# One stage of a block kernel: later sums for the second token half, and the first root spread ahead of the two other sums

## The chip, the cores and the metric

The kernel runs on one core of one Trainium2 chip, as one program. The metric is the device time of one execution in microseconds (us); 3064.71 us is the median of three runs.

Five engines work side by side, each through its own instructions in a fixed order: TensorE (PE; its weight loads are PEld), VectorE (DVE), ScalarE (ACT), GpSimd (POOL) and SyncE (SP), which here issues the loads and stores. An engine that reaches a wait for a semaphore stands until it is raised, and everything behind it stands as well.

## The reference, cut to what matters

The program is a mixer block, a SwiGLU block and a second layer stack over 1024 tokens of 1024 features. The change touches the seam of the first two:

```python
    y = merged @ w_out                                    # end of the mixer
    x = x + (1.0 + gt1) * rms_norm(y, post1_w[l])
    h = rms_norm(x, pre2_w[l]) * (1.0 + sc2) + sh2
    gate, up = jnp.split(h @ w_in, 2, axis=-1)            # the SwiGLU block begins
```

So two roots are wanted for each token: one of the mean of y², and one of the mean of the new x². The second is not taken from the new x: with r the first root's reciprocal and f the folded factor (1 + gt1)·post1_w, the mean of (x0 + f·r·y)² is worked out from three sums over the features, Σy², Σf²y² and Σx0·f·y, and the mean of x0². Both roots are so to be had before any residual is added.

## The kernel before

Tensors lie with features on the 128 partitions and tokens along the row: eight feature tiles of 128 x 1024. A product is taken to full float32 by splitting each operand into a high and a low part; `three` (L286 to L293) issues the three matmuls of one 128 x 128 x 512 step, high·high, low·high and high·low. "A step" of PE below is one such matmul. Weight slots are loaded raw, rounded by ACT (L274), and POOL subtracts to give the low part (L283, 128 x 1024).

The stage is one `side_by_side`: `Part`s that hold a generator for each engine. Each generator yields a planned time before each instruction, and the generators of one engine are merged by these times, once, when the program is built. The planned time is then gone: an engine has a fixed order and real semaphores. `dense` plans a pass of PE with 0.231 us a step and leaves the pauses that it is told.

`mixed` is the product with w_out. Its jobs are LATE_HALVES: output tiles 0 to 3 with both token halves (jobs n = 0 to 3), then tiles 4 to 7 for half 0 (n = 4 to 7), then tiles 4 to 7 for half 1 (n = 8 to 11): 8 k-tiles of 3 steps, 24 steps, for one half of one tile. So the first half's y is complete 96 steps before the second's; the 96 steps of half 1 are what PE has to do meanwhile. `ends[h]` is the planned end of half h.

Around it, for each job n, ACT copies y into `x1` (`mixed_sb` in the rows; L2726) and squares it into `sq` (L2731). DVE adds the square to `scaled_total` with f² (L2753; `ffn_hidden_box_sb`) and to `total` (L2755), and forms the cross product (L2776) and adds it (L2778). When a half has its sums, `statistics(h)`:

- PE sums `total` over the partitions with 4 narrow matmuls (L2789, "narrow 1"), then `scaled_total` and `cross` with 8 ("narrow 2");
- DVE scales (L2820), ACT takes the root (L2847), DVE the reciprocal (L2824), and writes it on a diagonal (L2814); PE spreads it over all partitions with a matmul by ones (L2795, "spread 0");
- DVE works out the second mean in five small instructions (L2831 to L2835), ACT takes the root, DVE the reciprocal (L2838) and the diagonal (L2814), PE spreads it ("spread 1").

`residual(h)` then runs over the eight feature tiles t: DVE multiplies y by f and spread 0 (L2871), x0 is added by DVE for even t (L2875) and by POOL for odd t (L2920); SP stores it (L2862); DVE multiplies by spread 1 (L2889, "norm"); ACT rounds the high part; the low part is made by DVE for even t (L2895) and by POOL for odd t (L2926).

`hidden` is the first four tiles of the SwiGLU block's first product, first for half 0, then for half 1, 24 steps each; a k-tile of it waits for the low part of its t. It stands on PE behind the 96 steps of half 1. Half 1's narrow matmuls and spreads stand within `hidden`'s half 0. A barrier of all engines ends the stage.

Of the kernel before, what the change touches and what calls it, by code (L numbers as in the profile page):

```python
# [159 lines left out]
def build(nc, a):  # L160
    ctx = ExitStack()
    with ctx:
# [2539 lines left out]
        with ExitStack() as scope:  # L2702
# [8 lines left out]
            x0_s, kept_x, sum_s, cross_s = (sem_again("x0_loaded"), sem_again("mix_kept"), sem_again("mix_sums"),  # L2711
                                            sem_again("mix_cross_sums"))
# [9 lines left out]
            pauses_at = lambda end: [(end + 5.0, 4.25), (end + 14.0, 4.25)]  # L2722

            def emit(e, link, m, cols, tile, src):
                n = place[(m, (0, 1) if m < 4 else (cols.start // HALF,))]
                nc.scalar.activation(x1[:, m, cols], src, ACT.Copy).then_inc(kept_x.sem, 1)  # L2726
                if n >= 2:
                    link.eng.wait_ge(*summed(n - 2))
                if n >= 6:
                    link.eng.wait_ge(*crossed(n - 2))  # L2730
                return nc.scalar.activation(sq[:, n % 2, cols] if n else total, src, ACT.Square)  # L2731
# [2673 lines left out]
```

## Time and profile before

| | us |
|---|---|
| the three runs | 3049.01, 3064.71, 3066.97 |
| profiled execution | 3044.3 |
| its span | 3042.5 |
| PE busy | 2856.5 (94%) |
| DVE busy | 1630.6 (54%) |
| ACT busy | 1069.9 (35%) |
| POOL busy | 1028.5 (34%) |

The profiled execution is 20.4 us under the median of the runs and 4.7 us under the lowest. The stage of the change lies near 1214 to 1309 us of the span; 1214.1 is where PE ends the first half's tiles. In the timeline a row is one instruction or some alike in a row, with its start, its length and, in brackets, how long the engine stood before it and what released it. A matmul's length there overlaps the next one's, so steps are read from start to start. An f32 matmul that the program issues once counts twice in a row.

### The profile page before, as it was taken

How to read it: one execution, taken by the hardware profiler on the slowest of the kernel's cores; microseconds unless marked ns; L12 is line 12 of the kernel's file. 1: busy time of each engine (PE TensorE's matmuls, PEld its weight loads, DVE VectorE, ACT ScalarE, POOL GpSimd, SP SyncE). 2: the span in 40 equal slices, each digit the busy share in tenths (PEclk: the TensorE clock that was granted, in tenths of full speed). 3: DMA queues.
4: the chain of work that ended last, by engine and by line, in shares of the span. 5: the costliest groups of instructions: out<-in, count | busy, mean ns of one | idle time of the engine just before them, and what ended most of it. 6: DMA issues, size and time to landing. Idle time of an engine off the chain costs nothing. (4 is left out here: it accounts for less than half of the span.)

```text
span 3042.5 us, 34865 instructions
## 1 busy us (share of the span) xinstructions
PE 2856.5 (94%) x14152; PEld 2173.4 (71%) x14152; DVE 1630.6 (54%) x1755; ACT 1069.9 (35%) x1479; POOL 1028.5 (34%) x557
## 2 busy tenths in 40 slices
PE   6999999999997989899999999899899998999897
PEld 5777777777775668678888788677566666776575
DVE  6362012235335465865555598543567673748647
ACT  5342221212116122423333345334344341347423
POOL 4241111214532121445445355431242331342422
PEclk9999999999998989899999999999899999999898
DMA  8111124652114343222222754312300002120021
GB/s 307 56 49 49 57 81 141 206 202 77 57 63 139 125 154 116 83 69 84 82 73 75 249 177 156 121 58 72 141 15 22 22 22 77 63 94 28 28 83 56
DMA packets 88587, 291.10 MB, mean 96 GB/s; under 512 B 9112, under 2 KB 13896, under 8 KB 87147
## 3 DMA queue, kind: packets, MB, share of 16 engines
q1 hardware_dynamic: 88428, 288.88, 28.2%
q8 instruction: 112, 1.84, 0.2%
q14 instruction: 47, 0.39, 0.0%
HBM read 224.23 MB, written 64.61 MB: 95 GB/s over the span
## 5 line engine op out<-in xcount | busy, mean ns | idle before, releaser
L283 POOL TENSOR_TENSOR w_lo_sb<-raw_w_sb,w_hi_sb 128x1024 fp32r<-128x1024 f32 x147 | 368.2, 2505 | 1144.7 <-ACT w_hi_sb L274 1144.6
L291 PE MATMUL ps<-h_hi_sb,w_hi_sb 128*128 128x512 f32 x720 | 299.2, 416 | 11.5 <-POOL w_lo_sb L283 7.2
L291 PE MATMUL ps<-h_lo_sb,w_hi_sb 128*128 128x512 f32 x720 | 287.7, 400 | 0.0
L291 PE MATMUL ps<-h_hi_sb,w_lo_sb 128*128 128x512 f32 x720 | 250.6, 400 | 0.0
L274 ACT ACTIVATE w_hi_sb<-raw_w_sb 128x1024 fp32r<-128x1024 f32 x147 | 154.9, 1054 | 202.9 <-PE ps L291 162.0
L291 PE MATMUL ps<-z_lo,w_hi_sb 128*128 128x512 f32 x512 | 207.2, 405 | 0.0
L291 PE MATMUL ps<-merged_parts_hi_sb,w_hi_sb 128*128 128x512 f32 x472 | 191.4, 405 | 13.4 <-POOL merged_parts_lo_sb L2926 8.6
L291 PE MATMUL ps<-merged_parts_lo_sb,w_hi_sb 128*128 128x512 f32 x472 | 187.2, 397 | 0.0
L291 PE MATMUL ps<-z_hi,w_hi_sb 128*128 128x512 f32 x384 | 164.7, 429 | 14.3 <-PEq L917 5.9
L291 PEld LDWEIGHTS ps<-h_hi_sb,w_hi_sb 128*128 128x128 f32 x720 | 137.7, 191 | 55.5 <-issue 13.7
L291 PE MATMUL ps<-merged_parts_hi_sb,w_lo_sb 128*128 128x512 f32 x472 | 177.3, 398 | 0.0
L291 PEld LDWEIGHTS ps<-h_hi_sb,w_lo_sb 128*128 128x128 f32 x720 | 137.6, 191 | 34.0
L291 PEld LDWEIGHTS ps<-h_lo_sb,w_hi_sb 128*128 128x128 f32 x720 | 137.8, 191 | 30.7 <-issue 1.0
L291 PE MATMUL ps<-z_hi,w_lo_sb 128*128 128x512 f32 x384 | 134.0, 403 | 0.0
L3885 PE MATMUL ps<-att_p_t_sb,vh_sb 128*128 128x512 f32 (+3 forms) x288 | 122.8, 508 | 1.6 <-ACT att_p_t_sb L4020 1.6
L3181 POOL TENSOR_TENSOR w_lo_sb<-ffn_weight_sums_sb,w_hi_sb 128x512 fp32r<-128x512 f32 x72 | 104.3, 1453 | 56.6 <-ACT w_hi_sb L3135 56.1
L291 PE MATMUL ps<-hid_hi_sb,w_hi_sb 128*128 128x512 f32 x300 | 119.1, 397 | 3.6 <-DVE hid_lo_sb L3454 3.6
L291 PE MATMUL ps<-h_hi,w_hi_sb 128*128 128x512 f32 x256 | 113.9, 445 | 7.1 <-POOL h_lo L3645 4.2
L291 PE MATMUL ps<-hid_lo_sb,w_hi_sb 128*128 128x512 f32 x300 | 119.4, 398 | 0.0
L291 PEld LDWEIGHTS ps<-z_lo,w_hi_sb 128*128 128x128 f32 x512 | 99.4, 194 | 27.4 <-issue 5.1
L291 PE MATMUL ps<-y_parts_hi_sb,w_hi_sb 128*128 128x512 f32 x224 | 96.7, 432 | 22.7 <-DVE y_parts_lo_sb L2326 8.8
L291 PE MATMUL ps<-hid_hi_sb,w_lo_sb 128*128 128x512 f32 x300 | 117.7, 392 | 0.0
(713 smaller groups left out, 6828.4 us busy)
## 6 DMA issues: line engine op xcount, KB each, us to landing
raw_w_sb<-in_w SPq DMA_DIRECT2D x229, 512.0 KB, 3.6
ada_late_sb<-in_ada SPq DMA_DIRECT2D x32, 512.0 KB, 3.6
inbox_sb<-gates_out SPq DMA_DIRECT2D x24, 512.0 KB, 4.1
ffn_hidden_out<-ffn_hidden_box_sb SPq DMA_DIRECT2D x22, 512.0 KB, 6.1
ffn_hidden_sb<-ffn_hidden_out SPq DMA_DIRECT2D x20, 512.0 KB, 5.6
ada_w<-in_ada SPq DMA_DIRECT2D x16, 512.0 KB, 12.3
gates_out<-outbox_sb SPq DMA_DIRECT2D x16, 512.0 KB, 2.6
inbox_sb<-sums_out SPq DMA_DIRECT2D x16, 512.0 KB, 4.8
```

What stands on the lines that cost most here:

```text
L274: nc.scalar.activation(w_hi[:, n % RING].rearrange("p t m -> p (t m)"), raw_w[:, n % RAW], ACT.Copy).then_inc(w_rounded.sem, 1)
L283: nc.gpsimd.tensor_tensor(w_lo[:, n % RING].rearrange("p t m -> p (t m)"), raw_w[:, n % RAW], flat_hi, ALU.subtract).then_inc(w_split.sem, 1)
L291: mm = nc.tensor.matmul(o, wt, xs, start=start and part == 0 and xs is x_hi, stop=stop and part == 1, skip_group_check=again)
L3181: nc.gpsimd.tensor_tensor(flat4(half_slot(w_lo, j)), weight_of(g, j), flat4(half_slot(w_hi, j)).bitcast(F32), ALU.subtract).then_inc(split ...
L3885: nc.tensor.matmul(ps[:, 6 + t, lo - HALF * t:HALF], v_of(u, s), pr[n % PR][:, 0:hi - lo], start=(s == 0), stop=(s == last(t))).then_inc(p ...
```

## The change

The sums of the second half's tiles n = 8 to 10 are no longer planned at their jobs' ends but from 23 us after the first half's end, 2.6 us apart. `total` is now added to ahead of `scaled_total`. Since the squares wait longer, those of n = 8 and 9 go to the half of `sq` that half 0 has left, and the cross products of half 1 use one half of the buffer of diagonals (`dg[:, 0]`). `statistics(h)` starts 4 us earlier in the plan, narrow 1 waits for `total` alone, and spread 0 comes ahead of narrow 2. The adds, norms and lows of `residual` were one walk of 2.0 us a step, each norm two steps and each low four behind its add; they are now three generators merged by time: adds from +7.4 us 1.0 us apart, norms from +15 us 1.3 us apart, lows 2.7 us behind their norms.

```diff
-            pauses_at = lambda end: [(end + 5.0, 4.25), (end + 14.0, 4.25)]
+            pauses_at = lambda end: [(end + 2.2, 1.7), (end + 5.6, 1.7), (end + 7.2, 3.4), (end + 13.0, 1.7)]
+
+            def squared(n):
+
+                if n < 4:
+                    return sq[:, n % 2] if n else total
+                return sq[:, n % 2, tokens(1 if n in (8, 9) else 0)]
...
+            def sum_at(n):
+
+                if 8 <= n < 11:
+                    return ends[0] + 23.0 + 2.6 * (n - 8)
+                return mixed.job_end[LATE_HALVES[n]] + 1.4
+
+            cross_at = lambda n: mixed.job_end[LATE_HALVES[n]] + 6.5 if n < 4 else sum_at(n) + (-0.6 if n in (7, 11) else 1.3)
...
-                        yield mixed.job_end[(m, hs)] + 1.4
+                        yield sum_at(n)
...
-                        nc.vector.scalar_tensor_tensor(scaled_total[:, cols], sq[:, n % 2, cols], f2[:, m:m + 1],
+                        nc.vector.tensor_tensor(total[:, cols], total[:, cols], squared(n), ALU.add).then_inc(sum_s.sem, 1)
+                        yield sum_at(n) + 1.2
+                        nc.vector.scalar_tensor_tensor(scaled_total[:, cols], squared(n), f2[:, m:m + 1],
                                                        scaled_total[:, cols], ALU.mult, ALU.add).then_inc(sum_s.sem, 1)
-                        nc.vector.tensor_tensor(total[:, cols], total[:, cols], sq[:, n % 2, cols], ALU.add
-                                                ).then_inc(sum_s.sem, 1)
...
-                A = ends[h] + 4.0
+                A = ends[h]
...
-                    yield A
+                    yield A + 2.2
+                    pe.wait_ge(*sum_s.at(2 * last + 1))
+                    narrow(total, 0, 2 * h).then_inc(narrow_s.sem, 1)
+                    yield A + 5.6
+                    pe.wait_ge(*diag_s.at(2 * h + 1))
+                    spread(0)
+                    yield A + 7.2
                     pe.wait_ge(*summed(last))
-                    narrow(total, 0, 2 * h).then_inc(narrow_s.sem, 1)
-                    yield A + 1.8
                     pe.wait_ge(*crossed(last))
                     narrow(scaled_total, 0, 2 * h + 1)
                     narrow(cross, 1, 2 * h + 1).then_inc(narrow_s.sem, 1)
-                    yield A + 5.5
-                    pe.wait_ge(*diag_s.at(2 * h + 1))
-                    spread(0)
-                    yield A + 9.0
+                    yield A + 13.0
                     pe.wait_ge(*diag_s.at(2 * h + 2))
                     spread(1)
...
-                    yield A + 5.4
+                    yield A + 10.7
                     dve.wait_ge(*narrow_s.at(2 * h + 2))
...
-                A = ends[h] + 12.6
-                PACE = 2.0
+                A, B = ends[h] + 7.4, ends[h] + 15.0
...
+                add_at = lambda t: A + 1.0 * t
+                norm_at = lambda t: B + 1.3 * t
```

The first place is DVE in the first half, from the first diagonal to the second. `mixed_sb` is y, `ps` a spread root, `half_stat_sb` the means and roots. Before:

```order
L2814 TENSOR_TENSOR mix_diag_sb_8320<-cst_sb_53,half_stat_sb_8321 128x512
L2831 TENSOR_TENSOR half_stat_sb_8321<-ps,half_stat_sb_8321 128x4
L2832 SCALAR_TENSOR_TENSOR half_stat_sb_8321<-ps,half_stat_sb_8321 128x4
L2833 TENSOR_TENSOR half_stat_sb_8321<-half_stat_sb_8321 128x4
L2834 SCALAR_TENSOR_TENSOR half_stat_sb_8321<-half_stat_sb_8321,fold_sb_55 128x4
L2835 TENSOR_SCALAR half_stat_sb_8321<-half_stat_sb_8321 128x4
L2753 SCALAR_TENSOR_TENSOR ffn_hidden_box_sb_8315<-mix_sq_sb_8318,mod_sb_54,ffn_hidden_box_sb_8315 128x512
L2755 TENSOR_TENSOR mix_total_sb_8319<-mix_total_sb_8319,mix_sq_sb_8318 128x512
L2838 RECIPROCAL half_stat_sb_8321<-half_stat_sb_8321 128x4
L2814 TENSOR_TENSOR mix_diag_sb_8320<-cst_sb_53,half_stat_sb_8321 128x512
L2776 SCALAR_TENSOR_TENSOR mix_sq_sb_8318<-x_again_sb_8317,fold_sb_55,mixed_sb_8316 128x512
L2778 TENSOR_TENSOR ffn_hidden_box_sb_8315<-ffn_hidden_box_sb_8315,mix_sq_sb_8318 128x512
```

Now:

```order
L2891 SCALAR_TENSOR_TENSOR mixed_sb_8316<-mixed_sb_8316,fold_sb_55,ps 128x512 x2
L2895 TENSOR_TENSOR mixed_sb_8316<-mixed_sb_8316,x_again_sb_8317 128x512
L2891 SCALAR_TENSOR_TENSOR mixed_sb_8316<-mixed_sb_8316,fold_sb_55,ps 128x512
L2851 TENSOR_TENSOR half_stat_sb_8321<-ps,half_stat_sb_8321 128x4
L2852 SCALAR_TENSOR_TENSOR half_stat_sb_8321<-ps,half_stat_sb_8321 128x4
L2853 TENSOR_TENSOR half_stat_sb_8321<-half_stat_sb_8321 128x4
L2854 SCALAR_TENSOR_TENSOR half_stat_sb_8321<-half_stat_sb_8321,fold_sb_55 128x4
L2855 TENSOR_SCALAR half_stat_sb_8321<-half_stat_sb_8321 128x4
L2891 SCALAR_TENSOR_TENSOR mixed_sb_8316<-mixed_sb_8316,fold_sb_55,ps 128x512
L2895 TENSOR_TENSOR mixed_sb_8316<-mixed_sb_8316,x_again_sb_8317 128x512
L2858 RECIPROCAL half_stat_sb_8321<-half_stat_sb_8321 128x4
L2833 TENSOR_TENSOR mix_diag_sb_8320<-cst_sb_53,half_stat_sb_8321 128x512
```

Four scalings and two adds of the residual now stand between the first and the second diagonal, most of them ahead of the small instructions (L2851 to L2855), where before there were two sums behind these.

The second place is PE between narrow 1 and narrow 2 of the first half (L291 is the product's steps). Before:

```order
L2789 MATMUL ps<-cst_sb_53,mix_total_sb_8319 128x1 x4
L291 MATMUL ps<-merged_parts_hi_sb_8312,w_hi_sb_50 128x512
L291 MATMUL ps<-merged_parts_lo_sb_8313,w_hi_sb_50 128x512
L291 MATMUL ps<-merged_parts_hi_sb_8312,w_lo_sb_51 128x512
L291 MATMUL ps<-merged_parts_hi_sb_8312,w_hi_sb_50 128x512
L291 MATMUL ps<-merged_parts_lo_sb_8313,w_hi_sb_50 128x512
L291 MATMUL ps<-merged_parts_hi_sb_8312,w_lo_sb_51 128x512
L2789 MATMUL ps<-cst_sb_53,ffn_hidden_box_sb_8315 128x1 x8
L2795 MATMUL ps<-mix_diag_sb_8320,cst_sb_53 128x512
```

Now:

```order
L2807 MATMUL ps<-cst_sb_53,mix_total_sb_8319 128x1 x4
L291 MATMUL ps<-merged_parts_hi_sb_8312,w_hi_sb_50 128x512
L291 MATMUL ps<-merged_parts_lo_sb_8313,w_hi_sb_50 128x512
L291 MATMUL ps<-merged_parts_hi_sb_8312,w_lo_sb_51 128x512
L291 MATMUL ps<-merged_parts_hi_sb_8312,w_hi_sb_50 128x512
L291 MATMUL ps<-merged_parts_lo_sb_8313,w_hi_sb_50 128x512
L291 MATMUL ps<-merged_parts_hi_sb_8312,w_lo_sb_51 128x512
L2813 MATMUL ps<-mix_diag_sb_8320,cst_sb_53 128x512
L2807 MATMUL ps<-cst_sb_53,ffn_hidden_box_sb_8315 128x1 x8
L291 MATMUL ps<-merged_parts_hi_sb_8312,w_hi_sb_50 128x512
```

Narrow 1 now stands behind 12 steps of half 1 in place of 18. Spread 0 is ahead of narrow 2, and spread 1 comes after nine more steps, after 27 of half 1 in all, where before it came after 39.

The third place is DVE at the end of the second half's sums. Before:

```order
L2753 SCALAR_TENSOR_TENSOR ffn_hidden_box_sb_8315<-mix_sq_sb_8318,mod_sb_54,ffn_hidden_box_sb_8315 128x512
L2755 TENSOR_TENSOR mix_total_sb_8319<-mix_total_sb_8319,mix_sq_sb_8318 128x512
L2871 SCALAR_TENSOR_TENSOR mixed_sb_8316<-mixed_sb_8316,fold_sb_55,ps 128x512
L2889 SCALAR_TENSOR_TENSOR half_scaled_sb_8322<-mixed_sb_8316,fold_sb_55,ps 128x512
L2776 SCALAR_TENSOR_TENSOR mix_sq_sb_8318<-x_again_sb_8317,fold_sb_55,mixed_sb_8316 128x512
L2778 TENSOR_TENSOR ffn_hidden_box_sb_8315<-ffn_hidden_box_sb_8315,mix_sq_sb_8318 128x512
L2889 SCALAR_TENSOR_TENSOR half_scaled_sb_8322<-mixed_sb_8316,fold_sb_55,ps 128x512
L2895 SCALAR_TENSOR_TENSOR merged_parts_lo_sb_8313<-half_scaled_sb_8322,mod_sb_54,merged_parts_hi_sb_8312 128x512
L2889 SCALAR_TENSOR_TENSOR half_scaled_sb_8322<-mixed_sb_8316,fold_sb_55,ps 128x512
L2753 SCALAR_TENSOR_TENSOR ffn_hidden_box_sb_8315<-mix_sq_sb_8318,mod_sb_54,ffn_hidden_box_sb_8315 128x512
L2755 TENSOR_TENSOR mix_total_sb_8319<-mix_total_sb_8319,mix_sq_sb_8318 128x512
L2895 SCALAR_TENSOR_TENSOR merged_parts_lo_sb_8313<-half_scaled_sb_8322,mod_sb_54,merged_parts_hi_sb_8312 128x512
```

Now:

```order
L2765 TENSOR_TENSOR mix_total_sb_8319<-mix_total_sb_8319,mix_sq_sb_8318 128x512
L2911 SCALAR_TENSOR_TENSOR half_scaled_sb_8322<-mixed_sb_8316,fold_sb_55,ps 128x512
L2767 SCALAR_TENSOR_TENSOR ffn_hidden_box_sb_8315<-mix_sq_sb_8318,mod_sb_54,ffn_hidden_box_sb_8315 128x512
L2791 SCALAR_TENSOR_TENSOR mix_diag_sb_8320<-x_again_sb_8317,fold_sb_55,mixed_sb_8316 128x512
L2796 TENSOR_TENSOR ffn_hidden_box_sb_8315<-ffn_hidden_box_sb_8315,mix_diag_sb_8320 128x512
L2919 SCALAR_TENSOR_TENSOR merged_parts_lo_sb_8313<-half_scaled_sb_8322,mod_sb_54,merged_parts_hi_sb_8312 128x512
L2765 TENSOR_TENSOR mix_total_sb_8319<-mix_total_sb_8319,mix_sq_sb_8318 128x512
L2767 SCALAR_TENSOR_TENSOR ffn_hidden_box_sb_8315<-mix_sq_sb_8318,mod_sb_54,ffn_hidden_box_sb_8315 128x512
L2791 SCALAR_TENSOR_TENSOR mix_diag_sb_8320<-x_again_sb_8317,fold_sb_55,mixed_sb_8316 128x512
L2796 TENSOR_TENSOR ffn_hidden_box_sb_8315<-ffn_hidden_box_sb_8315,mix_diag_sb_8320 128x512
L2765 TENSOR_TENSOR mix_total_sb_8319<-mix_total_sb_8319,mix_sq_sb_8318 128x512
L2767 SCALAR_TENSOR_TENSOR ffn_hidden_box_sb_8315<-mix_sq_sb_8318,mod_sb_54,ffn_hidden_box_sb_8315 128x512
```

Before, the sums were spread among scalings and norms, and the last low part came behind the last total. Now the sums of n = 8 to 11 stand one behind the other, behind all but one of the norms (L2911), with the last low part (L2919) among them; the last total comes after four more instructions. On PE narrow 1 of half 1, which needs that total, now stands behind four k-tiles of `hidden`, before behind six.

## Rows read from the trace of the kernel before

**Rows 1.** Windows by stretch: length, busy of each engine (instructions), clock.

```profile
1225.00:1245.00 20.00, 17.02 (x71) 12.75 (x69) 19.73 (x28) 6.36 (x11) 7.59 (x6) 1.00 0.40 122
1245.00:1265.00 20.00, 12.31 (x38) 8.88 (x38) 19.40 (x20) 8.73 (x14) 11.66 (x7) 0.57 0.28 89
1265.00:1310.00 45.00, 43.26 (x185) 33.64 (x186) 23.00 (x37) 17.48 (x24) 17.89 (x11) 1.00 0.24 85
```

**Rows 2.** Timeline of PE, first half: start, length, instruction, idle before.

```profile
1218.29 0.95 PE L2789 MATMUL ps<-cst_sb,mix_total_sb 128*128 128x1 f32 x8
...
1220.58 1.84 PE L2789 MATMUL ps<-cst_sb,ffn_hidden_box_sb 128*128 128x1 f32 x16
...
1223.46 0.40 PE L291 MATMUL ps<-merged_parts_lo_sb,w_hi_sb 128*128 128x512 f32 x1
1223.69 0.40 PE L291 MATMUL ps<-merged_parts_hi_sb,w_lo_sb 128*128 128x512 f32 x1
...
1227.63 1.13 PE L2795 MATMUL ps<-mix_diag_sb,cst_sb 128*128 128x512 f32 x2 [0.73 <-DVE mix_diag_sb L2814]
```

**Rows 3.** Timeline of PE, from the first hidden tile on.

```profile
1245.24 0.50 PE L291 MATMUL ps<-merged_parts_hi_sb,w_hi_sb 128*128 128x512 f32 x1 [2.48 <-POOL merged_parts_lo_sb L2926]
...
1254.15 0.80 PE L291 MATMUL ps<-merged_parts_hi_sb,w_hi_sb 128*128 128x512 f32 x1 [5.53 <-POOL merged_parts_lo_sb L2926]
...
1259.12 1.70 PE L2789 MATMUL ps<-cst_sb,mix_total_sb 128*128 128x1 f32 x8
...
1266.40 0.79 PE L291 MATMUL ps<-merged_parts_hi_sb,w_hi_sb 128*128 128x512 f32 x1
...
1307.49 0.40 PE L291 MATMUL ps<-merged_parts_hi_sb,w_lo_sb 128*128 128x512 f32 x1
```

**Rows 4.** Timeline of DVE, 1216 to 1259.

```profile
1216.08 0.68 DVE L2755 TENSOR_TENSOR mix_total_sb<-mix_total_sb,mix_sq_sb 128x512 f32<-128x512 f32 x1
...
1219.92 0.69 DVE L2814 TENSOR_TENSOR mix_diag_sb<-cst_sb,half_stat_sb 128x512 f32<-128x512 f32 x1
...
1222.85 0.16 DVE L2833 TENSOR_TENSOR half_stat_sb<-half_stat_sb 128x4 f32<-128x4 f32 x1
1223.04 2.25 DVE L2834 SCALAR_TENSOR_TENSOR half_stat_sb<-half_stat_sb,fold_sb 128x4 f32<-128x4 f32 x1
...
1228.88 0.74 DVE L2871 SCALAR_TENSOR_TENSOR mixed_sb<-mixed_sb,fold_sb,ps 128x512 f32<-128x512 f32 x1
1229.66 0.69 DVE L2875 TENSOR_TENSOR mixed_sb<-mixed_sb,x_again_sb 128x512 f32<-128x512 f32 x1
...
1257.73 0.68 DVE L2755 TENSOR_TENSOR mix_total_sb<-mix_total_sb,mix_sq_sb 128x512 f32<-128x512 f32 x1
1258.33 2.85 DVE L2895 SCALAR_TENSOR_TENSOR merged_parts_lo_sb<-half_scaled_sb,mod_sb,merged_parts_hi_sb 128x512 fp32r<-128x512 f32 x1
```

**Rows 5.** Windows up to and behind the last total.

```profile
1228.88:1258.33 29.45, 19.95 (x74) 14.41 (x73) 29.18 (x34) 12.72 (x20) 14.99 (x10) 0.81 0.33 107
1258.33:1262.90 4.57, 4.15 (x15) 3.54 (x14) 4.54 (x3) 0.89 (x2) 3.99 (x2) 0.50 0.27 56
```

**Rows 6.** Lines of DVE, 1228.9 to 1264: busy us, mean ns.

```profile
L2895 DVE SCALAR_TENSOR_TENSOR merged_parts_lo_sb<-half_scaled_sb,mod_sb,merged_parts_hi_sb 128x512 fp32r<-128x512 f32 x4 | 7.1, 1784 | 0.0
L2889 DVE SCALAR_TENSOR_TENSOR half_scaled_sb<-mixed_sb,fold_sb,ps 128x512 f32<-128x512 f32 x8 | 5.9, 736 | 0.0
...
L2753 DVE SCALAR_TENSOR_TENSOR ffn_hidden_box_sb<-mix_sq_sb,mod_sb,ffn_hidden_box_sb 128x512 f32<-128x512 f32 x3 | 4.3, 1445 | 0.1
```

**Rows 7.** Timeline of POOL, 1242 to 1249.

```profile
1242.69 1.27 POOL L2920 TENSOR_TENSOR mixed_sb<-mixed_sb,x_again_sb 128x512 f32<-128x512 f32 x1 [3.94 <-DVE mixed_sb L2871]
...
1246.69 2.58 POOL L283 TENSOR_TENSOR w_lo_sb<-raw_w_sb,w_hi_sb 128x1024 fp32r<-128x1024 f32 x1 [1.50 <-ACT w_hi_sb L274]
```

**Rows 8.** Windows at an early short pause of PE.

```profile
180.00:185.00 5.00, 3.30 (x38) 2.64 (x36) 5.00 (x3) 1.91 (x1) 4.28 (x4) 1.00 0.34 105
185.00:190.00 5.00, 5.00 (x32) 4.17 (x31) 3.63 (x7) 0.00 (x0) 2.71 (x4) 0.66 0.00 0
```

More of the change, by code:

```diff
@@ L2727, in emit @@
                 if n >= 2:
[L2728 to L2731, printed above, removed]
+                    link.eng.wait_ge(*(summed(n - 2) if n < 8 else crossed(n - 2) if n < 10 else summed(n - 4)))
+                return nc.scalar.activation(squared(n), src, ACT.Square)
             def merged_there(k, h):
@@ L2762, in on_dve @@
                     for n, (m, hs) in enumerate(LATE_HALVES):
-                        yield mixed.job_end[(m, hs)] + (8.0 if n < 4 else 2.7)
+                        yield cross_at(n)
                         cols = slice(hs[0] * HALF, (hs[-1] + 1) * HALF)
@@ new lines, in adds @@
+                def adds(dve):
+                    for t in range(8):
+                        yield add_at(t)
+                        if t == 0:
+                            dve.wait_ge(*spread_s.at(2 * h + 1))
+                            dve.wait_ge(*crossed(place[(7, (h,))]))
+                        nc.vector.scalar_tensor_tensor(x1[:, t, cols], x1[:, t, cols], fold[:, 8 + t:9 + t],
+                                                       ps[:, 2 * h], ALU.mult, ALU.mult).then_inc(app_s.sem, 1)
+                        if t % 2 == 0:
+                            dve.wait_ge(*app_s.at(8 * h + t + 1))
+                            nc.vector.tensor_tensor(x1[:, t, cols], x1[:, t, cols], x0[:, t, cols], ALU.add
+                                                    ).then_inc(res_dve.sem, 1)
@@ new lines, in norms @@
+                def norms(dve):
+                    for t in range(8):
+                        yield norm_at(t)
+                        n = 8 * h + t
+                        if t == 0:
+                            dve.wait_ge(*spread_s.at(2 * h + 2))
+                        dve.wait_ge(*added(t))
+                        if n >= 4:
+                            if t % 2:
+                                dve.wait_ge(*lo_pool_s.at((n - 4) // 2 + 1))
+                            else:
+                                dve.wait_ge(*lo_dve_s.at((n - 4) // 2 + 1))
+                        nc.vector.scalar_tensor_tensor(tmp[:, n % 4], x1[:, t, cols], fold[:, 16 + t:17 + t],
+                                                       ps[:, 2 * h + 1], ALU.mult, ALU.mult).then_inc(scaled_s.sem, 1)
@@ new lines, in lows @@
+                def lows(dve):
+                    for t in range(0, 8, 2):
+                        yield norm_at(t) + 2.7
+                        n = 8 * h + t
+                        dve.wait_ge(*hi_s.at(n + 1))
+                        nc.vector.scalar_tensor_tensor(H[1][:, t, cols], tmp[:, n % 4], mod[:, 24 + t:25 + t],
+                                                       H[0][:, t, cols].bitcast(F32), ALU.add, ALU.subtract
+                                                       ).then_inc(lo_dve_s.sem, 1)
@@ L2899, in on_act @@
+                def on_dve(dve, link):
+                    return ordered(adds(dve), norms(dve), lows(dve))
                 def on_act(act, link):
                     for t in range(8):
-                        yield A + PACE * (t + 2) + 1.6
+                        yield norm_at(t) + 0.8
                         n = 8 * h + t
```

92 lines of the change are left out of this document (34 added, 58 removed).

## The prediction

> **What bounds the kernel now.** I read the windows by stretch first, then the timelines of PE and DVE, then the lines of DVE. The whole span says little: PE is busy in nearly all of it. Stage by stage it differs. From 1225 to 1265 DVE is busy 39.1 of 40 us, while PE has only 17.0 and then 12.3 of 20, the latter at a granted clock of 0.57; from 1265 on PE is busy 43.3 of 45 at full clock [rows 1]. So DVE sets the pace up to 1265 and PE after it.
>
> In PE's timeline [rows 2, 3] the reader is to see how DVE's work stops PE. Spread 1 waits only 0.73 us for its diagonal, but the first half of `hidden` waits 2.48 and 5.53 us for low parts, and after the second wait the steps stay slow until 1266.4. Narrow 1 of half 1 begins at 1259.1, some 0.8 us after the last total, whose row starts at 1257.73 [rows 4]. From there on everything is a chain: 1307.49 is PE's last step, and its end, a step later, is taken as the stage's end, 1307.7. A barrier follows, so what the stage loses or gains passes on one for one.
>
> The third thing to see is why DVE is slow. The stretch from the first residual scaling to the last total takes 29.45 us [rows 5]. In it 33 instructions begin: 24 scalings and multiply-adds and 9 additions. Alone, one of the first kind starts 0.66 us after the last (its row is some 0.74 long and overlaps), an addition 0.61, and an addition that needs the instruction just ahead 0.12 later: 1228.88 to 1229.66 is 0.78 [rows 4]. That makes 24 x 0.66 + 9 x 0.61 + 6 x 0.12 = 22.0 us. So 7.4 us are lost. The lines of DVE show where: the norms, which read a PSUM bank, take 736 ns each, the low parts and the sums with two operands in SBUF 1784 and 1445 [rows 6]. The long ones stand beside POOL: its weight subtraction at 1246.69 takes 2.58 us, and its residual adds 1.27 [rows 7].
>
> **The change, term by term.** The count of instructions stays: the same sums, scalings, narrow matmuls and steps are only placed otherwise, so each term is a wait.
>
> *First half's statistics.* PE ends the first half's tiles at 1214.1. Narrow 1 now comes 12 steps later, not 18; a step is 0.233 us [rows 2]: 1216.9. The last total ended at 1216.8 before [rows 4] and now goes ahead of its multiply-add, 0.7 us earlier, so no wait. From narrow 1's start to the first diagonal's end it was 1218.29 to 1220.61, 2.3 us: now 1219.2. PE meanwhile has 0.9 for narrow 1 and six steps, and is there at 1219.2 too. Narrow 2 with one spread took 2.65 (1220.58 to a step before 1223.46 [rows 2]); nine steps take 2.1: PE stands at spread 1 at 1224.0.
>
> *The second root.* DVE can scale from 1220.4, when spread 0 (1.1) is there. Ahead of the five small instructions now stand four scalings and two additions, 4.1 us, and the second addition meets POOL's first (1.27 long, about 0.5 left of it): 1225.0. The five take 0.2 each (1222.85 to 1223.04 [rows 4]). In the kernel before one of them met POOL and took 2.25 in place of 0.16, so the price of such a meeting lies between 0 and 2.1; here POOL's second addition has some 1.1 left, which I take: 1227.1. While ACT takes the root, a scaling and an addition (1.4) run, then reciprocal and diagonal (0.9): 1229.4. PE waits 1229.4 - 1224.0 = 5.4 us where it waited 0.73.
>
> *Up to `hidden`.* Spread 1 costs 1.0, and 96 - 27 = 69 steps remain, 16.1 us: `hidden` starts at 1246.5. The low parts, which follow norms at a pace of 1.3 instead of 2.0, are there, so the waits of 2.48 and 5.53 go. Four k-tiles (12 steps, 2.8) bring PE to narrow 1 of half 1 at 1249.3. What is late next is the last total.
>
> *The last total.* From the second diagonal to it DVE now has 30 instructions, 22 of the first kind and 8 additions, four of them dependent: 22 x 0.66 + 8 x 0.61 + 4 x 0.12 = 19.9 us, so 1249.3 if nothing meets POOL. 19 of them read two operands in SBUF. The lower bound for what POOL takes is 0; the upper one is all that POOL is busy in the two stretches of [rows 5], 15.0 + 4.0 = 19 us. The nearest row is the same work before: the 17 such instructions up to the last total lost 7.4, and the two behind it, a low part and a product, which now stand ahead of it, took 4.57 in place of 1.44, another 3.1 [rows 5]. I take 7.4 + 3.1 = 10.5: 1259.8. PE waits 10.5 us there, more than the 8.0 of its two long waits before.
>
> The row shows an instruction of two SBUF operands lasting as long as POOL's beside it. The Trainium skill, page "SBUF — State Buffer", section "SBUF: two separate sides", says that the pair of ports which DVE and GpSimd share is a lock held for a whole instruction, the other engine being fully blocked, and no splitting of bandwidth. That speaks against a change that stands 14 such instructions almost back to back. By a splitting, 19 in place of 17 would lose 7.4 x 19/17 = 8.3, and the time would be 2.2 us less than mine; the rows of 2.85 and 2.25 us go with the lock.
>
> *The tail.* From narrow 1 PE has 192 - 12 = 180 steps, 42.0 us; narrow 1, narrow 2 with spread 0 and spread 1, 4.55; and the same wait for the second root as in the first half, since the order is the same, 5.4. After the long waits the clock is low. After an early pause of 1.7 us the next 5 us stood at 0.66, which is 1.7 us lost [rows 8]; before the change the time from 1254.15 to 1266.40 [rows 3] went at about 0.58, 5.1 lost. One such loss lies inside the wait for the second root, the other does not; I take 2.5, nearer the first, since PE then has work without a wait. In sum 1259.8 + 42.0 + 4.55 + 5.4 + 2.5 = 1314.2, against 1307.7: **6.5 us more**. After half 1's second diagonal (1272.3) DVE has 15 instructions of 0.66 and an addition left, 10.6 us, some 15 with meetings at the rate above; the low parts are wanted from 1314.2 - 96 x 0.233 = 1291.8 on: no wait.
>
> *Costs of nothing.* ACT takes both roots of a half in a row, ahead of the first tile of half 1: PE stands at spread 1 for the same root anyway; were that tile's bank wanted before, PE would lose up to the 2 us to its release. POOL's first weight subtraction goes behind three additions, some 4 us; POOL is busy 11.7 of 20 us in its fuller stretch [rows 1] and can make that good, else PE waits those 4 us for the weights. SP's stores follow the additions, now closer together, and nothing waits for them before the stage's end.
>
> **The rivals.** *Faster than before:* DVE and POOL hardly meet, because POOL does its additions early, in the first half's scalings, which read PSUM. For it: scalings are not slowed [rows 6]. Against it: POOL's four weight subtractions, 2.5 each, remain, and now fall in the sums. It decides if the meetings cost under 4 us in place of 10.5. With none, the second diagonal is there at 1228.3 and the last total at 1248.2, just as PE arrives: 1248.2 + 42.0 + 4.55 + 4.3 + 1.7 = 1300.8, 7 us less, some 3058. Chance 0.22.
>
> *Nothing left of it:* the stretch is bound by DVE's work, which is the same, and it only begins 8 us earlier. If the meetings cost 7.4 as before, and the clock loss is 1.7, the sum is 3.9 less, 2.6 over. Within 3 us of before: 0.20.
>
> *Slower still:* the clock stays low as long as it did at 1254 (2.6 more than taken), and POOL's full 19 us fall on DVE (8.5 more): 17.6 us over, 3082. Against it: some of POOL's time must fall beside the 11 norms and scalings. Over 14 us: 0.08.
>
> That the change does not do what it says is not a case here: the three places of the order show each move.
>
> **How the numbers follow.** The forecast, 3 to 14 us more, has 0.50. The profiled execution took 3044.3 us, so its like would take 3050.8. It lies 20 us under the median; one trace doesn't say where these lie, and I assume them outside this stage, so I add 6.5 to the median: 3064.7 + 6.5 = 3071. The cases reach from 7 less to 18 more, 3058 to 3082. The three runs before spread over 18 us, so that their median is itself uncertain by 6 to 8: I take 3050 to 3084, which leaves out most of the slowest case and the farther corner of the fastest. A change of 1% is 31 us, about what a measurement of this kernel can tell from none. No case reaches that; 0.03 on each side is left for what I don't see.
>
> **What would show it.** Right: spread 1 of the first half waits 4 to 6 us for the diagonal; `hidden` starts without a wait; narrow 1 of half 1 stands 8 to 13 us behind DVE's last total; the sums of n = 8 to 11 have rows over 1.3 us; spread 1 of half 1 waits again. Wrong: the last total before 1252, which gives the faster rival; spread 1's wait under 2 us, which says that DVE's four scalings were not in the way; low parts still late for `hidden`, which says that norms were held up by ACT or POOL. The sum would fail first at the 10.5 us, of which only the like is measured, then at the clock.

## The result, and the profile after

The changed kernel takes 3066.40 us, the kernel before 3053.48 (medians of twenty runs each); the ratio is 1.0039, 95% interval 1.0029 to 1.005, so 9 to 15 us slower. Forecast were 6.5 us more, 3071 within 3050 to 3084. The loss is under the 1% that the prediction took as what a measurement can tell from none; with twenty runs the interval tells it. That 3071 lies only 4.6 us from 3066.40 is luck: the forecast was added to a median of three runs, 3064.7, which is 11.2 us above that of twenty, and the loss of 12.9 us was forecast 6.4 too small.

Runs of one kernel spread over some 20 us, more than most effects here. So I also measure the stage in each trace: from the end of the first half's tiles (the start of narrow 1 of half 0 less its 12 steps of 0.233 us, or 18 in the kernel before) to DVE's first instruction of the next stage. That is 94.85 us before and 105.44 after, 10.6 more, which the interval of 9 to 15 holds. Times "into the stage" count from that start. They repeat well: spread 1 of half 0 comes 15.06 us in in the changed kernel and, within 0.01, in the four kernels below that leave the first half's order as it is; 11.58 in u_early and in the three that share its order there.

PE's timeline after, to be held against [rows 2, 3]; columns as there:

```profile
1216.82 0.95 PE L2807 MATMUL ps<-cst_sb,mix_total_sb 128*128 128x1 f32 x8
1219.20 1.13 PE L2813 MATMUL ps<-mix_diag_sb,cst_sb 128*128 128x512 f32 x2
1220.17 1.84 PE L2807 MATMUL ps<-cst_sb,ffn_hidden_box_sb 128*128 128x1 f32 x16
...
1229.08 2.07 PE L2813 MATMUL ps<-mix_diag_sb,cst_sb 128*128 128x512 f32 x2 [4.86 <-DVE mix_diag_sb L2833]
...
1261.23 1.86 PE L2807 MATMUL ps<-cst_sb,mix_total_sb 128*128 128x1 f32 x8 [9.90 <-DVE mix_total_sb L2765]
...
1265.67 1.91 PE L2813 MATMUL ps<-mix_diag_sb,cst_sb 128*128 128x512 f32 x2
1267.37 2.13 PE L2807 MATMUL ps<-cst_sb,ffn_hidden_box_sb 128*128 128x1 f32 x16
...
1276.32 2.07 PE L2813 MATMUL ps<-mix_diag_sb,cst_sb 128*128 128x512 f32 x2 [4.60 <-DVE mix_diag_sb L2833]
...
1318.03 0.39 PE L291 MATMUL ps<-merged_parts_hi_sb,w_lo_sb 128*128 128x512 f32 x1
```

The reader is to see three waits: 4.86 us at spread 1 of half 0, 9.90 at narrow 1 of half 1, 4.60 at spread 1 of half 1. Before, the same three were 0.73 and none [rows 2, 3]. The waits of 2.48 and 5.53 for low parts [rows 3] are gone. The rows of narrow 1 (1.86 in place of 0.95) and of the spreads (1.91 to 2.07 in place of 1.1) show matmuls at half speed: behind the waits the steps start 0.43 us apart in place of 0.233. The windows say how long, with the granted clock third from the end:

```profile
1225.00:1245.00 20.00, 15.92 (x57) 12.10 (x58) 17.37 (x25) 10.51 (x17) 12.53 (x8) 0.83 0.37 118
1245.00:1265.00 20.00, 10.10 (x41) 8.14 (x40) 18.27 (x21) 5.40 (x9) 8.57 (x4) 0.73 0.22 74
1265.00:1320.00 55.00, 49.20 (x199) 37.87 (x198) 23.38 (x36) 15.26 (x22) 17.50 (x11) 0.91 0.20 68
```

Where [rows 1] had 17.0 and 12.3 us of PE in the first two stretches, now there are 15.9 and 10.1, and the clock, full from 1265 on before, is now 0.91 there.

DVE's timeline after, answering to [rows 4]:

```profile
1225.38 1.06 DVE L2853 TENSOR_TENSOR half_stat_sb<-half_stat_sb 128x4 f32<-128x4 f32 x1
...
1228.34 0.69 DVE L2833 TENSOR_TENSOR mix_diag_sb<-cst_sb,half_stat_sb 128x512 f32<-128x512 f32 x1
...
1241.33 2.39 DVE L2919 SCALAR_TENSOR_TENSOR merged_parts_lo_sb<-half_scaled_sb,mod_sb,merged_parts_hi_sb 128x512 fp32r<-128x512 f32 x1 [2.39 <-ACT merged_parts_hi_sb L2932]
1243.63 1.78 DVE L2765 TENSOR_TENSOR mix_total_sb<-mix_total_sb,mix_sq_sb 128x512 f32<-128x512 f32 x1
...
1250.07 2.86 DVE L2765 TENSOR_TENSOR mix_total_sb<-mix_total_sb,mix_sq_sb 128x512 f32<-128x512 f32 x1
1252.86 2.82 DVE L2767 SCALAR_TENSOR_TENSOR ffn_hidden_box_sb<-mix_sq_sb,mod_sb,ffn_hidden_box_sb 128x512 f32<-128x512 f32 x1
...
1260.49 0.68 DVE L2765 TENSOR_TENSOR mix_total_sb<-mix_total_sb,mix_sq_sb 128x512 f32<-128x512 f32 x1
...
1263.78 0.69 DVE L2833 TENSOR_TENSOR mix_diag_sb<-cst_sb,half_stat_sb 128x512 f32<-128x512 f32 x1
1267.61 0.75 DVE L2891 SCALAR_TENSOR_TENSOR mixed_sb<-mixed_sb,fold_sb,ps 128x512 f32<-128x512 f32 x1 [3.14 <-PE ps L2813]
```

The third small instruction meets POOL's second addition, 1.26 us long (1.06 us for 0.16), the second diagonal ends at 1229.0, and the deferred sums meet POOL: 1.78, 2.86 and 2.82 us for instructions that start 0.61 to 0.66 us apart alone. Not all do: of the sixteen instructions of the sums of n = 8 to 11, four have rows over 1.3 us. The last total ends 47.1 us into the stage, 2.8 later than before (44.2).

### The profile page after: what moved, and what is told of

It is laid out like the page before. It is cut to its first block and busy times, and to the rows that moved or that the text cites. A ratio compares the mean times of both kernels' runs of the same rounds, so it can differ in the third digit from the quotient of the medians.

```text
span 3056.3 us, 34861 instructions
## 1 busy us (share of the span) xinstructions
PE 2862.0 (94%) x14152; PEld 2178.9 (71%) x14152; DVE 1626.7 (53%) x1755; ACT 1067.5 (35%) x1477; POOL 1031.9 (34%) x557
## 5 line engine op out<-in xcount | busy, mean ns | idle before, releaser
L291 PE MATMUL ps<-h_hi_sb,w_hi_sb 128*128 128x512 f32 x720 | 299.6, 416 | 13.8 <-POOL w_lo_sb L283 9.8
L291 PE MATMUL ps<-h_lo_sb,w_hi_sb 128*128 128x512 f32 x720 | 289.2, 402 | 0.0
L291 PE MATMUL ps<-h_hi_sb,w_lo_sb 128*128 128x512 f32 x720 | 251.0, 401 | 0.0
L291 PE MATMUL ps<-z_lo,w_hi_sb 128*128 128x512 f32 x512 | 206.6, 403 | 0.0
L291 PE MATMUL ps<-merged_parts_hi_sb,w_hi_sb 128*128 128x512 f32 x472 | 190.5, 404 | 3.0 <-PEq L538 1.2
L291 PE MATMUL ps<-merged_parts_lo_sb,w_hi_sb 128*128 128x512 f32 x472 | 189.1, 401 | 0.0
L291 PEld LDWEIGHTS ps<-h_hi_sb,w_hi_sb 128*128 128x128 f32 x720 | 137.9, 192 | 57.2 <-issue 13.2
L291 PE MATMUL ps<-z_hi,w_hi_sb 128*128 128x512 f32 x384 | 164.8, 429 | 14.3 <-PEq L917 5.9
L291 PE MATMUL ps<-merged_parts_hi_sb,w_lo_sb 128*128 128x512 f32 x472 | 176.4, 396 | 0.0
L291 PEld LDWEIGHTS ps<-h_hi_sb,w_lo_sb 128*128 128x128 f32 x720 | 138.0, 192 | 33.9
L291 PEld LDWEIGHTS ps<-h_lo_sb,w_hi_sb 128*128 128x128 f32 x720 | 138.5, 192 | 30.8 <-issue 1.0
L291 PE MATMUL ps<-z_hi,w_lo_sb 128*128 128x512 f32 x384 | 134.3, 404 | 0.0
L291 PE MATMUL ps<-hid_hi_sb,w_hi_sb 128*128 128x512 f32 x300 | 119.7, 399 | 3.6 <-DVE hid_lo_sb L3484 3.6
L291 PE MATMUL ps<-h_hi,w_hi_sb 128*128 128x512 f32 x256 | 113.7, 444 | 7.2 <-POOL h_lo L3675 4.2
L291 PE MATMUL ps<-hid_lo_sb,w_hi_sb 128*128 128x512 f32 x300 | 119.9, 400 | 0.0
L291 PEld LDWEIGHTS ps<-z_lo,w_hi_sb 128*128 128x128 f32 x512 | 99.4, 194 | 28.0 <-issue 5.1
L291 PE MATMUL ps<-y_parts_hi_sb,w_hi_sb 128*128 128x512 f32 x224 | 97.6, 436 | 22.4 <-DVE y_parts_lo_sb L2326 8.7
L291 PE MATMUL ps<-hid_hi_sb,w_lo_sb 128*128 128x512 f32 x300 | 118.4, 395 | 0.0
```

The lines of the kernel that those rows point to most:

```text
L291: mm = nc.tensor.matmul(o, wt, xs, start=start and part == 0 and xs is x_hi, stop=stop and part == 1, skip_group_check=again)
```

## The experiments

All are timed beside the kernel before. A diff is against the changed kernel unless said; "stage" is the length defined above.

| kernel | stage, us | ratio to before (95%) |
|---|---|---|
| before | 94.85 | 1 |
| changed | 105.44 | 1.0039 (1.0029 to 1.005) |
| u_early | 97.79 | 1.0002 (0.9987 to 1.0017) |
| sums_early | 102.60 | 1.0052 (1.0032 to 1.0073) |
| warm | 99.44 | 1.0023 (1.0006 to 1.0041) |
| after_short_lo | 99.34 | 1.002 (1.0009 to 1.0031) |
| before_short_lo | 88.22 | 0.9967 (0.9953 to 0.9981) |
| shift | 93.52 | 0.9991 (0.9973 to 1.0009) |
| early_shift | 92.15 | 0.9991 (0.9973 to 1.0009) |
| early_warm | 96.80 | 1.0005 (0.9989 to 1.0021) |
| early_shift2 | 92.05 | 0.9989 (0.9974 to 1.0004) |
| early_warm34 | 95.56 | 1.0021 (1.0005 to 1.0037) |

Ratios and stages don't always rank alike (early_warm34 has a shorter stage than early_warm and a higher ratio, and so has sums_early against the changed kernel, in both pairs with overlapping intervals). One microsecond of stage is 0.0003 of the ratio, so differences of a few us are told by the stages, each from one profiled execution.

**The second root behind four scalings (u_early).**

```diff
-                    yield A + 10.7
+                    yield A + 8.2
-                    yield A + 12.2
+                    yield A + 9.2
-                        yield A + (4.3, 11.8)[n]
+                        yield A + (4.3, 8.6)[n]
```

> The changed kernel with only DVE's plan of the second root moved: the five small instructions, the reciprocal and the second diagonal come after one scaling and one addition of the residual (and one scaling more) instead of after four scalings and two additions, in both halves; PE's order is untouched. Theory A (the four scalings hold the second root back, but up to the last total DVE's work sets the time): the waits at spread 1 fall from 4.9 and 4.6 us to under 1; the last total stays within 1.5 us of 1260.5, so the wait at narrow 1 of half 1 grows from 9.9 to 14 to 15; the stage ends 5 to 7 us earlier, ratio to the kernel before 1.0015 to 1.0025. Rival B (PE's waits add up and DVE does not bind): both waits go and the third stays at 9.9, the stage ends 10 to 12 us earlier, ratio 0.9995 to 1.0007.

PE's timeline of this kernel:

```profile
1229.49 1.12 PE L2813 MATMUL ps<-mix_diag_sb,cst_sb 128*128 128x512 f32 x2 [1.39 <-DVE mix_diag_sb L2833]
...
1263.66 1.86 PE L2807 MATMUL ps<-cst_sb,mix_total_sb 128*128 128x1 f32 x8 [14.14 <-DVE mix_total_sb L2765]
...
1275.03 1.12 PE L2813 MATMUL ps<-mix_diag_sb,cst_sb 128*128 128x512 f32 x2 [1.37 <-DVE mix_diag_sb L2833]
```

The stage is 7.65 us shorter. As A has it, the waits at the second root fall to 1.39 and 1.37, and the wait at narrow 1 grows to 14.14, since the last total comes only 1.5 us earlier (45.6 us in). The gain is above A's 5 to 7 because PE's clock isn't lost behind the two short waits: their rows of spread 1 are 1.12 long, not 2.07, and from spread 1 of half 1 to the stage's end it takes 40.7 us in place of 43.1. B's 10 to 12 are not reached. The ratio, 1.0002, lies below A's range and would fit B, but its interval holds the stage's 1.0010 and A's lower end too.

**The deferral of the sums (sums_early).**

```diff
-                if 8 <= n < 11:
-                    return ends[0] + 23.0 + 2.6 * (n - 8)
```

> The changed kernel with the sums of n = 8 to 10 back at their jobs' ends (1.4 us behind them, as in the kernel before); all else is as changed. Theory A (DVE's work up to the last total is the same whichever order it has): the last total within 2.5 us of 1260.5, rather earlier since the sums fill the 2.4 us that DVE stood at 1241; spread 1 of half 0 waits some 3 us longer because n = 8's sums come ahead of the second root, and the hidden tiles wait for low parts again; the stage ends within 3 us of the changed kernel's, ratio 1.003 to 1.005. Rival C (the deferral itself is what costs, by making the last total late): the last total at 1250 to 1253, narrow 1 of half 1 without a long wait, the stage ends 8 to 10 us earlier, ratio 1.0005 to 1.0015.

The stage is 2.8 us shorter than the changed kernel's, at the edge of A, and 7.8 longer than before's. The last total ends 46.7 us in, 0.35 earlier than with the deferral, and narrow 1 waits 9.45. So the deferral is not what makes the last total late, as long as the second root stands behind the scalings; with that root early it was not tried. Spread 1 of half 0 waits 4.88 as before the edit, not 3 us longer as I had expected, and the hidden tiles do not wait for low parts; both were wrong. C is out. In half 1 PE's timeline reads:

```profile
1281.66 3.41 PE L2805 MATMUL ps<-cst_sb,ffn_hidden_box_sb 128*128 128x1 f32 x16
...
1290.60 1.12 PE L2811 MATMUL ps<-mix_diag_sb,cst_sb 128*128 128x512 f32 x2 [1.48 <-DVE mix_diag_sb L2831]
```

Here narrow 2 and the nine steps behind it stayed at half speed too (narrow 2 took 2.13 in the changed kernel, and its steps were fast), and yet spread 1 stands 15.1 us behind narrow 1 as in the changed kernel; only its wait is shorter, 1.48 in place of 4.60. So what PE loses behind spread 0 is covered by the wait for the second root. The gain of 2.8 is 0.35 from the last total and 2.5 behind spread 1, where the clock is not lost again (row 1.12).

**The price of the meetings with POOL (after_short_lo, before_short_lo).** In both kernels the same edit:

```diff
+            part = slice(0, 8 if n in short else SLOT * P)
...
+            short.update(range(stream["slot"] + 8, stream["slot"] + 12))
```

> The changed kernel with POOL's four weight subtractions of this stage cut from 1024 to 8 columns, so that the low parts of four weight slots are stale (left out: 4 x 2.5 us of POOL's work). Theory A: these four cost DVE about 6 us in meetings (rows of 2.86, 2.82, 2.39 and 1.50 us in place of 0.66 each), the last total comes 5 to 7 us earlier, the waits at spread 1 stay at 4 to 5 us, the stage ends 5 to 7 us earlier, ratio about 1.002. Rival E (the meetings merely take the place of other waits of DVE, for low parts or squares): under 2 us, ratio 1.0035 or more.

> The kernel before with the same four weight subtractions cut from 1024 to 8 columns (left out: 4 x 2.5 us of POOL's work). Theory A (meetings of DVE with POOL cost both kernels about the same and are not what sets them apart): the stage ends 4 to 7 us earlier than before's, ratio 0.9977 to 0.9987, so that the changed kernel with the same cut stays some 10 us behind it. Rival G (the change made the meetings worse, and that is its loss): under 2 us, ratio 0.9994 or more.

The stage is shorter by 6.1 us in the changed kernel and by 6.6 in the one before. In DVE's timeline of the latter, the low parts (L2898 here) and the scaled sums (L2756), 1784 and 1445 ns in the mean before [rows 6], stand at what they take alone, but for one low part of 1.11:

```profile
1236.14 0.75 DVE L2898 SCALAR_TENSOR_TENSOR merged_parts_lo_sb<-half_scaled_sb,mod_sb,merged_parts_hi_sb 128x512 fp32r<-128x512 f32 x1
1236.81 0.74 DVE L2756 SCALAR_TENSOR_TENSOR ffn_hidden_box_sb<-mix_sq_sb,mod_sb,ffn_hidden_box_sb 128x512 f32<-128x512 f32 x1
...
1253.88 0.75 DVE L2898 SCALAR_TENSOR_TENSOR merged_parts_lo_sb<-half_scaled_sb,mod_sb,merged_parts_hi_sb 128x512 fp32r<-128x512 f32 x1
```

So these four weight subtractions cost either kernel some 6 us, and without them the two still lie 11.1 us apart. The meetings decide how late the last total is; those with the weight subtractions don't set the two kernels apart. E and G are out. POOL's additions and low parts are still there in both, and what their meetings cost was not tried.

**The low clock behind the waits (warm, early_warm, early_warm34).**

```diff
+                def fill(bank, n):
+                    for _ in range(n):
+                        nc.tensor.matmul(ps[:, bank, 256:512], ones, x0[:, 0, 0:256], start=True, stop=True)
...
+                    if h:
+                        fill(2 * h, 18)
...
+                    fill(1 if h else 3, 8)
```

> The changed kernel with idle matmuls put into PE's three long waits (128 x 128 by 256 columns, float32, into PSUM columns that are overwritten later and read by nobody): 18 ahead of narrow 1 of half 1, 8 ahead of each spread 1. DVE's, ACT's and POOL's work is untouched. Theory A (the low clock behind the waits costs beside the waits themselves, since it makes spread 0 of half 1 and so the second root late): the granted clock from 1261 to 1270 is 1.0 in place of 0.59, spread 0 of half 1 stands 1.3 us earlier and ends 0.8 us sooner, steps behind spread 1 of half 1 are full speed at once; the stage ends 3.5 to 4.5 us earlier, ratio about 1.0026. Rival D (clock loss inside the waits is covered by them): only the steps behind the last spread 1 gain, 1.5 to 2 us, ratio about 1.0034.

The stage is 6.0 us shorter, more than A said. Spread 1 of half 1 comes 58.8 us in, not 62.3; behind the two second roots the steps are fast at once. Narrow 1 of half 1 also comes earlier, at 45.3 us in place of 47.2: with PE faster behind the first wait, the 2.39 us that DVE stood ahead of 1241.33 shrink (below, on ACT). Of the 6.0, 1.9 lie ahead of narrow 1, 1.7 between it and spread 1, and 2.5 behind spread 1. Yet 2.49 us without work were left ahead of narrow 1, and the clock fell there, 0.80 over the next 8.5 us. The same fill was tried on u_early, at narrow 1 of half 1 alone, with 28 and then 34 matmuls:

> u_early with 28 idle matmuls (128 x 128 by 256 columns, float32) ahead of narrow 1 of half 1, whose wait there was 14.1 us. Theory A (behind the wait the low clock delays narrow 1, spread 0 and narrow 2 of half 1, and with them the second root): the clock stays at 1.0 behind the wait, the stage ends 2 to 3.5 us earlier than u_early's, ratio about 0.9995 to 1.0003. Rival D: the loss is covered by the wait for the second diagonal, under 1 us, ratio 1.0008 to 1.0015.

> early_warm with 34 idle matmuls in place of 28, so that PE does not stand for the last 2.1 us ahead of narrow 1 of half 1, in which the clock had fallen all the same. Theory A (the low clock behind the wait delays narrow 1, spread 0 and narrow 2 of half 1): these three run at full clock, spread 1 of half 1 is 1 to 1.5 us earlier than in early_warm (56.1 us into the stage), the stage 95.3 to 96.0 us (96.80 in early_warm, 97.79 in u_early). Rival D (covered by the wait for the second diagonal): within 0.4 us of 96.8.

With 28 the gain is 1.0 us, at the edge of D and far from A; 2.12 us without work were left. With 34 nothing is left, and the stage is 2.2 us shorter than u_early's, spread 1 of half 1 1.2 us earlier than with 28. The windows from narrow 1 on, first with 28, then with 34 (clock third from the end):

```profile
1268.11:1277.00 8.89, 8.89 (x41) 6.67 (x41) 5.55 (x15) 1.32 (x3) 0.44 (x1) 0.81 0.08 29
```

```profile
1259.85:1268.00 8.15, 7.40 (x42) 5.61 (x40) 6.13 (x15) 2.11 (x4) 1.23 (x1) 1.00 0.09 33
```

So the loss of clock between narrow 1 and spread 0 is not covered by the wait for the second diagonal: D is out. The fill is no way to run the kernel, only a price tag.

**Where narrow 1 of half 1 stands on PE (shift).**

```diff
-                A = ends[h]
+                A = ends[h] + (9.8 if h else 0.0)
-                A, B = ends[h] + 7.4, ends[h] + 15.0
+                A, B = (ends[h] + (9.8 if h else 0.0) + by for by in (7.4, 15.0))
-                           keep=1, pauses=pauses_at(ends[1]))
+                           keep=1, pauses=pauses_at(ends[1] + 9.8))
```

> The changed kernel with the second half's statistics, residual and pauses planned 9.8 us later, so that narrow 1 of half 1 stands behind 54 steps of the hidden tiles in place of 12; the first half and the second root's place among the scalings are untouched. Theory A (PE's wait of 9.9 us for the last total is a matter of PE's order, since all of half 0's low parts are there by 1250): narrow 1 waits under 1.5 us, the clock stays up, the stage ends 9 to 11 us earlier than the changed kernel's, bound then by half 1's chain from the last total to the last low part (31 us) and 75 steps behind it; ratio 1.000 to 1.0010. Rival F (the wait only moves: half 1's low parts come too late for the hidden tiles): 3 to 5 us earlier, ratio 1.002 to 1.003.

PE's timeline of this kernel:

```profile
1268.44 1.05 PE L2807 MATMUL ps<-cst_sb,mix_total_sb 128*128 128x1 f32 x8 [0.21 <-DVE mix_total_sb L2765]
...
1271.55 1.13 PE L2813 MATMUL ps<-mix_diag_sb,cst_sb 128*128 128x512 f32 x2 [0.55 <-DVE mix_diag_sb L2833]
...
1281.43 1.75 PE L2813 MATMUL ps<-mix_diag_sb,cst_sb 128*128 128x512 f32 x2 [4.16 <-DVE mix_diag_sb L2833]
...
1293.98 0.50 PE L291 MATMUL ps<-merged_parts_hi_sb,w_hi_sb 128*128 128x512 f32 x1 [0.50 <-POOL merged_parts_lo_sb L2953]
```

The stage is 11.9 us shorter, all of the loss and 1.3 more. The last total comes at the same 47.1 us; narrow 1 waits 0.21 in place of 9.90, and its row is 1.05 long, at full clock (1.00 from 1268.44 to 1276). Of the gain, 9.8 us are the 42 steps and 2.1 lie between narrow 1 and spread 1, where the clock had been low. DVE does what it did before the edit up to there; PE has only been given 42 more steps ahead of the wait. Spread 1 of half 1 still waits 4.16, and half 1's low parts are late by 0.5 and less. A holds, F doesn't.

**Both together (early_shift, early_shift2).** On top of u_early:

```diff
-                A = ends[h]
+                A = ends[h] + (12.0 if h else 0.0)
-                A, B = ends[h] + 7.4, ends[h] + 15.0
+                A, B = ends[h] + (19.4 if h else 7.4), ends[h] + (23.6 if h else 15.0)
-                           keep=1, pauses=pauses_at(ends[1]))
+                           keep=1, pauses=pauses_at(ends[1] + 12.0))
```

> u_early with the second half's statistics and scalings planned 12 us later and its norms 8.6 us later, so that narrow 1 of half 1 stands behind 63 steps of the hidden tiles. Theory A (the two costs of the change, the second root behind four scalings and narrow 1 ahead of what PE could do, are both of order and add up): no wait over 1.5 us at narrow 1 or at spread 1 of half 0, the stage some 13 us shorter than the changed kernel's and 2 to 4 us shorter than before's, ratio 0.9985 to 0.9995. Rival F (half 1's chain of low parts bounds either way): no better than u_early, ratio 1.0005 to 1.0015.

The stage is 92.15 us, 13.3 below the changed kernel's and 2.7 below before's. The two gains alone are 7.65 and 11.9: they don't add up, 6.3 are missing. Low parts are what PE now waits for:

```profile
1249.39 0.51 PE L291 MATMUL ps<-merged_parts_hi_sb,w_hi_sb 128*128 128x512 f32 x1 [1.79 <-DVE merged_parts_lo_sb L2919]
...
1279.39 0.77 PE L291 MATMUL ps<-merged_parts_hi_sb,w_hi_sb 128*128 128x512 f32 x1 [4.70 <-DVE merged_parts_lo_sb L2919]
```

With three short ones behind, these waits come to 7.6 us, where shift had 0.8 and u_early none. Then (early_shift2) the second diagonal straight behind its root, ahead of the second scaling, with ACT's root 0.3 earlier in the plan and half 1's norms at +22.0; the line as it differs from the changed kernel (early_shift has 9.2 there):

```diff
-                    yield A + 12.2
+                    yield A + 8.35
```

> early_shift with two finer moves: in both halves the reciprocal and second diagonal come straight behind the five small instructions, ahead of the second scaling, so that the diagonal no longer meets POOL's first addition (its row was 1.78 us there, 0.69 alone); and half 1's norms are planned 1.6 us earlier. Theory A: spread 1 of half 0 waits under 0.4 us (1.39 before), half 1's first low part is there 1.5 to 3 us earlier, the stage takes 90.3 to 91.5 us (92.15 in early_shift, 94.85 in the kernel before, 105.44 in the changed one), ratio 0.998 to 0.999. Rival (DVE's work behind the last total is the bound, whatever its order): the stage stays within 0.5 us of 92.15.

92.05 us: the rival holds, though the other parts of A came true (spread 1 of half 0 waits nowhere, and half 1's first low part is 2.4 us earlier). PE's timeline shows what bounds now:

```profile
1281.02 0.77 PE L291 MATMUL ps<-merged_parts_hi_sb,w_hi_sb 128*128 128x512 f32 x1 [3.52 <-DVE merged_parts_lo_sb L2919]
...
1285.83 0.80 PE L291 MATMUL ps<-merged_parts_hi_sb,w_hi_sb 128*128 128x512 f32 x1 [1.91 <-DVE merged_parts_lo_sb L2919]
...
1291.84 0.50 PE L291 MATMUL ps<-merged_parts_hi_sb,w_hi_sb 128*128 128x512 f32 x1 [0.47 <-POOL merged_parts_lo_sb L2953]
```

Spread 1 waits nowhere, but low parts are late for the hidden tiles: by 3.52, 1.91 and 0.47 in half 1, two of them DVE's and one POOL's, and by 2.57 in half 0. Neither version is faster than the kernel before by more than its interval (0.9991 and 0.9989); that they beat it rests on the stage's 2.7 and 2.8 us.

## Why the prediction was right, and where it was off

*The bound.* DVE sets the pace up to the last total: held, but for one wait for ACT (below). Moving the sums (sums_early) or the second root (u_early) shifts the last total by 0.35 and 1.5 us; cutting POOL's work shifts it by 5.4 (41.7 us in).

*The second root.* Forecast a wait of 5.4 us in both halves behind four scalings, with a meeting of 1.1 on the small instruction; measured 4.86 and 4.60, and 1.06 us for an instruction of 0.16. u_early shows that the scalings' place is the cause.

*Up to `hidden`.* It starts without a wait, as forecast.

*The last total.* Forecast 1259.8 (45.7 us in); it came 47.1 in, 1.4 later. The meetings were sized well, though that price was only taken from the like of them in the kernel before: from the second diagonal's end (14.9 us in) it took 32.2 us, of which 19.9 are the 30 instructions alone and 2.39 a wait; the rest, 9.9, stands against 10.5. (The 8.3 for a splitting leaves out the 3.1 that the prediction had measured for two of the nineteen, so this sum doesn't tell a lock from a splitting. Rows do: POOL's two subtractions take 5.64 us, from 1249.50 to 1255.14, and DVE's two sums beside them, of 2.86 and 2.82 us above, end at 1255.68, 0.54 behind the second, which is about what one takes alone.) What I missed is that wait. ACT's timeline shows where it comes from:

```profile
1226.87 0.20 ACT L2867 ACTIVATE half_stat_sb<-half_stat_sb 128x4 f32<-128x4 f32 x1 [8.66 <-DVE half_stat_sb L2855]
...
1237.37 0.60 ACT L2732 ACTIVATE mixed_sb<-ps 128x512 f32<-128x512 f32 x1 [1.77 <-PE ps L291]
...
1240.58 0.71 ACT L2932 ACTIVATE merged_parts_hi_sb<-half_scaled_sb,mod_sb 128x512 fp32r<-128x512 f32 x1
```

ACT evacuates a tile of half 1 at 1237.37, having stood 1.77 us for PE, which is late by the wait at spread 1 and slow behind it; the high parts of `hidden` stand behind that, and DVE's third low part waits for one of them. I had priced ACT's order at nothing. In warm, with PE's clock up, the same low part waits 0.48:

```profile
1255.58 2.39 DVE L2926 SCALAR_TENSOR_TENSOR merged_parts_lo_sb<-half_scaled_sb,mod_sb,merged_parts_hi_sb 128x512 fp32r<-128x512 f32 x1 [0.48 <-ACT merged_parts_hi_sb L2939]
```

That is 1.9 us less, and by 1.9 the last total is earlier; DVE's rows behind it are the same to 0.03. So 1.9 us of this wait come from PE's low clock behind spread 1, by way of ACT.

*The tail.* Forecast 54.4 us from narrow 1 to the last step, measured 57.0. The step that failed is "One such loss lies inside the wait for the second root": narrow 1 and six steps at half speed made spread 0 late (1265.67, 4.4 us behind narrow 1 where half 0 had 2.4; its diagonal, begun at 1263.78, was there at 1264.4), and spread 0, slow itself, starts DVE's scalings at 1267.61 and so the second root. Only what is lost behind spread 0 lies inside that wait (sums_early). Forecast 12.5 us from narrow 1 to spread 1, measured 15.1: that is the 2.6. Behind spread 1 the 2.5 of clock that I took were right. early_warm34 shows the mechanism, with the second root early: at full clock that stretch is 8.8 us where early_warm took 10.3.

*The rivals.* Faster, with no meetings: out, since the meetings were there (6.1 us in after_short_lo) and even without those that the weight subtractions cause the stage is 4.5 longer than before's. Nothing left of it: out by the interval. Slower still, over 14: not reached by the stage's 10.6, though the interval goes to 15 and a part of its clock term was real.

What the forecast didn't say: the wait at narrow 1, its largest term, was curable by order alone. I took PE's 12 steps of `hidden` ahead of narrow 1 as given; 42 more were ready and nothing else was needed.

## What to carry to other kernels

Work that was only moved on the bound engine did not make its last result earlier here; what the other engine does meanwhile is then a matter of where its wait stands in its own order, and ready work behind that wait is the first thing to look for. A clock loss is hidden by a wait only if nothing that ends this wait runs at that clock. When two instruction streams of a fixed order are moved, follow the third that serves both (here ACT, between evacuations and high parts) before pricing it at nothing.

## What the runs showed of the hardware

A wait of 1.39 us at spread 1 left the clock up (u_early: the row behind is 1.12 us), and so did one of 2.57 ahead of a step of `hidden` in early_shift2 (1.00 over the next 6.8 us). The 2.12 in early_warm and the 4.86 after the change didn't (the rows of spread are 1.91, some 3 us on, and 2.07); after the latter, the steps stood at half speed to 1233.9. The length of a wait alone does not tell, then, whether the clock falls. Behind the wait of 9.90 us the 8.1 us from narrow 1 of half 1 on went at 0.59, which is 3.3 us lost. And POOL's weight subtractions, 2.5 us each and needed anyway, cost the stage some 1.6 us each in either kernel (6.1 and 6.6 us for four), although they meet other instructions of DVE in the one than in the other.
